# First RMSNorm of a hybrid block: its weight spread by TensorE from one row, its squares shared by two engines, the first weight chunk a transfer of its own, and warm-up matmuls set between the steps

## The chip, the cores and the metric

The kernel runs on one core of one Trainium2 chip. The metric is the device time of one execution in microseconds (us). The core has TensorE (PE; its weight loads are shown apart as PEld), VectorE (DVE), ScalarE (ACT), GpSimd (POOL) and SyncE (SP), and 16 DMA engines.

## What is computed

One streaming-encoder block on 256 tokens of width 1024 (D), all in float32. Cut to what matters:

```python
h = rmsnorm(x, g_mix)                 # x * rsqrt(mean(x*x) + eps) * g_mix
u = h @ w_in                          # w_in 1024 x 5128
cb, cc, cx, q, k, v, fl, gc, ga = split_cols(u)
y_conv = short_gated_conv(cb, cc, cx, conv_w) @ w_conv_o
y_attn = forgetting_attention(q, k, v, log_sigmoid(fl + b_f)) @ w_attn_o
x = x + (sigmoid(gc) * y_conv + sigmoid(ga) * y_attn) @ w_out
h2 = rmsnorm(x, g_ffn)
x = x + moe_ffn(h2, ...)              # top 4 of 32 experts, 12 MB of weights each
return rmsnorm(x, g_final)
```

## The kernel before

The program is written engine by engine: each engine has its own list of instructions in a fixed order, and they meet at semaphores. There is no scheduler, so the order on an engine is the order in the code.

**First norm.** `x` comes as two transfers of 128 tokens (`x_loaded[t]`), then `g_mix` as one transfer that writes the 4 KB row to all 128 partitions (`g_mix_b`, 512 KB). ACT squares each half row and sums it (`squares`), DVE adds the two sums, ACT takes the root, DVE the reciprocal (`root_of`), and DVE makes `h_tok = x * rstd * g_mix` in halves of 512 columns.

**Turning h.** `turn_h(t)` on PE transposes `h_tok` in 128x128 blocks into PSUM banks 4 to 7, four blocks to a bank, each bank signalled by `h_turned`. ACT copies a bank as the high part `hT[0]` (`hT_high`), DVE subtracts to get the low part `hT[1]` (`hT_low`). Matmuls run in a fast format that keeps a part of float32, so each product is made of three: high by high, low by high, high by low.

**Mixer.** `w_in` and the branch weights are worked off in 112 chunks of 128 rows by 512 columns (`CHUNKS`). SP loads uses of 1 MB (four chunks) into a ring of 16 slots. For each chunk, ACT makes the high part (`high_part`), DVE the low part (`low_part`, for chunk 0 POOL), and PE runs `products(c)`: for a `w_in` chunk whose result lies feature by token, 12 matmuls of 128x256. ACT and DVE work up to four chunks ahead (`NSPLIT`). A slot is loaded again once `low_ready` says that its chunks are used. Chunk 0 needs `low_ready` at 1. On DVE that signal stands behind the third low part of h:

```python
for i in range(4):
    if i == 3:
        dve.wait_ge(first_low_ready, 1)
        dve.engine_nop().then_inc(low_ready, 1)
    dve.wait_ge(hT_high, i + 1)
    ... hT[1] = ps[4 + i] - hT[0] ...   # .then_inc(hT_low, 1)
```

**Experts.** The weights of all 32 experts (12 MB each) stream through the same ring. Each load waits until PE has used its slot (`gu_freed`, `down_freed`). The first loads of experts wait for mixer chunks.

**Warm-up.** PE has nothing to do until `h_tok` exists. `stay_warm(bank, n)` runs n bf16 matmuls of 256 columns on the identity, whose results nobody reads: `WARM_UP` = 36 of them at the start, 8 more between `turn_h(1)` and chunk 0.

## Time and profile before

| | us |
|---|---|
| median of 3 runs | 1132.7 (1132.38 to 1132.84) |
| the profiled execution | 1132.0 |
| its span, first to last instruction | 1130.3 |
| PE busy | 1048.0 (93%) |
| DVE busy | 300.1 (27%) |
| ACT busy | 229.6 (20%) |
| POOL busy | 72.6 (6%) |
| DMA, mean over the span | 386 GB/s |

The span is the time from the first to the last instruction. A busy share is an average over stages that differ: the first 14 us are the norm, the mixer runs to about 196 us, and the experts fill the rest.

### The profile page before, as it was taken

Reading aid. Unit: us, or ns where it says so; the run is one execution under the profiler, and the core shown is the slowest. Engines: PE = TensorE matmul, PEld = TensorE weight load, DVE = VectorE, ACT = ScalarE, POOL = GpSimd, SP = SyncE. Lnnn points to the kernel's source line nnn. Section 1 sums busy time; section 2 is a strip of 40 time slices with the busy share of each in tenths; the row PEclk is TensorE's granted clock in tenths of the full one; section 3 lists DMA queues with packets and bytes.
Section 4 is the critical chain, followed back from the end, with each engine's and each line's share of the span. In section 5 each row is a group of like instructions: output and inputs, shape, how many; then the busy total and the mean of one; then the engine's idle time right before and its main releaser. Section 6 shows DMA issues by size and latency. Waiting matters only on the chain.

```text
span 1130.3 us, 14001 instructions
## 1 busy us (share of the span) xinstructions
PE 1048.0 (93%) x5704; PEld 525.9 (47%) x5704; DVE 300.1 (27%) x617; ACT 229.6 (20%) x532; POOL 72.6 (6%) x106
## 2 busy tenths in 40 slices
PE   8999999999999989989999879999998998989995
PEld 7988997444343333333333333343333333334442
DVE  5467666412121212121212121112121212111211
ACT  5456544311111111111110001111111111111112
POOL 3043722000000000000000000000000000000000
PEclk9999999999999999999999979999999999999998
DMA  9983545899999999999999999999999999999985
GB/s 318 387 321 113 214 164 213 313 426 428 428 429 428 428 428 430 428 429 429 428 430 429 429 429 427 429 427 428 429 429 429 429 428 427 430 429 427 428 364 206
DMA packets 43636, 436.80 MB, mean 386 GB/s; under 512 B 5328, under 2 KB 5328, under 8 KB 18896
## 3 DMA queue, kind: packets, MB, share of 16 engines
q1 hardware_dynamic: 43152, 435.23, 92.4%
q0 software_dynamic: 448, 1.06, 0.3%
q8 instruction: 26, 0.43, 0.2%
q14 instruction: 10, 0.08, 0.0%
HBM read 435.23 MB, written 1.05 MB: 386 GB/s over the span
## 4 chain that ended last, share of the span: by engine, by line
PE 54%; DMA 38%; DVE 4%; ACT 2%; issue 1%; POOL 0%; SPq 0%; DVEq 0%; ACTq 0%
DMA ring<-in_w_down 38%; PE ps L1426 19%; PE ps L1446 16%; PE ps L1223 9%; PE ps L1380 3%; PE ps L1215 2%; PE ps L1411 1%; DVE w_low L875 1%; PE ps L1389 1%; PE ps L1434 1%; DMA g_mix_b<-in_g_mix 1%; ACT act_T L792 1%; ACT p_sb L753 1%; PE ps L1547 1%; DVE p_sb L983 0%
## 5 line engine op out<-in xcount | busy, mean ns | idle before, releaser
L1426 PE MATMUL ps<-ring,xsT 128*64 128x512 f32 x2048 | 453.3, 595 | 2.5 <-DVEq L1170 2.5
L1446 PE MATMUL ps<-ring,act_T 128*64 128x512 f32 x1024 | 242.3, 625 | 59.6 <-DMA ring<-in_w_down 51.4
L1426 PEld LDWEIGHTS ps<-ring,xsT 128*64 128x64 f32 x2048 | 146.1, 137 | 275.6 <-issue 269.8
L1446 PEld LDWEIGHTS ps<-ring,act_T 128*64 128x64 f32 x1024 | 73.8, 143 | 206.3 <-issue 137.5
L1079 DVE TENSOR_SCALAR glu<-ps 128x512 f32<-128x512 f32 x32 | 22.1, 692 | 369.5 <-PE ps L1426 369.5
L1090 DVE SCALAR_TENSOR_TENSOR ys_low<-ps,slot_gate,ys_high 128x512 fp32r<-128x512 f32 x32 | 24.0, 751 | 352.8 <-ACT ys_high L796 352.8
L788 ACT ACTIVATE sig<-glu 128x512 f32<-128x512 f32 x32 | 20.2, 630 | 440.6 <-DVE glu L1079 440.6
L1223 PE MATMUL ps<-hT,w_high 128*128 128x256 f32 x576 | 108.5, 288 | 0.6 <-DVEq L920 0.4
L875 DVE TENSOR_TENSOR w_low<-ring,w_high 128x512 fp32r<-128x512 f32 x111 | 87.4, 803 | 55.5 <-ACT w_high L661 55.1
L1223 PEld LDWEIGHTS ps<-hT,w_high 128*128 128x128 f32 x576 | 89.3, 191 | 2.0 <-issue 0.9
L661 ACT CAST w_high<-ring 128x512 fp32r<-128x512 f32 x112 | 67.9, 619 | 69.8 <-PE ps L1223 58.9
L1223 PE MATMUL ps<-hT,w_low 128*128 128x256 f32 x288 | 81.4, 283 | 0.0
L796 ACT ACTIVATE ys_high<-ps,slot_gate 128x512 fp32r<-128x512 f32 x32 | 22.0, 687 | 284.8 <-PE ps L1446 284.8
L1380 PEld LDWEIGHTS ps<-pick,x_res 128*128 128x128 f32 x544 | 66.6, 196 | 27.3 <-issue 26.0
L1380 PE MATMUL ps<-pick,x_res 128*128 128x128 f32 x544 | 72.9, 288 | 0.5 <-DVE pick L1056 0.5
L1223 PEld LDWEIGHTS ps<-hT,w_low 128*128 128x128 f32 x288 | 55.0, 191 | 0.0
L775 ACT ACTIVATE xsT<-ps,g_ffn_row 128x128 f32<-128x128 f32 x136 | 38.8, 369 | 26.0 <-PE ps L1380 26.0
L1411 PE MATMUL ps<-ys_high,back 64*128 64x512 f32 x132 | 29.5, 442 | 3.4 <-DVE ys_low L1090 3.4
L1411 PE MATMUL ps<-ys_low,back 64*128 64x512 f32 x132 | 26.2, 391 | 0.0
L1389 PE MATMUL ps<-ident,act_sb 128*128 128x128 f32 x128 | 24.0, 310 | 0.0
L1389 PEld LDWEIGHTS ps<-ident,act_sb 128*128 128x128 f32 x128 | 17.9, 209 | 13.0 <-DVE act_sb L1085 10.5
L1085 DVE SCALAR_TENSOR_TENSOR act_sb<-lin,swi 128x512 f32<-128x512 f32 x32 | 22.2, 693 | 3.6
(239 smaller groups left out, 630.4 us busy)
## 6 DMA issues: line engine op xcount, KB each, us to landing
ring<-in_w_gate_up SPq DMA_DIRECT2D x128, 2048.0 KB, 26.8
ring<-in_w_down SPq DMA_DIRECT2D x63, 2048.0 KB, 23.8
ring<-in_w_in SPq DMA_DIRECT2D x20, 1024.0 KB, 14.2
ring<-in_w_out SPq DMA_DIRECT2D x4, 1024.0 KB, 4.9
ring<-in_w_conv_o SPq DMA_DIRECT2D x2, 1024.0 KB, 14.0
ring<-in_w_attn_o SPq DMA_DIRECT2D x2, 1024.0 KB, 14.0
ring<-in_w_down SPq DMA_DIRECT2D x2, 1024.0 KB, 7.9
x_res<-in_x SPq DMA_DIRECT2D x2, 512.0 KB, 3.7
```

What stands on the lines that cost most here:

```text
L661: act.copy(w_high[c % NSPLIT][:, :], chunk_in_ring(c)).then_inc(high_ready, 1)
L775: ins = act.activation(xsT[parity][:, 4 * half + k, :], bank[:, P * k:P * k + P], ACT.Copy, scale=g_ffn_row[:, i, j:j + 1])
L875: dve.tensor_tensor(w_low[c % NSPLIT][:, :], chunk_in_ring(c), w_high[c % NSPLIT][:, :].bitcast(F32), ALU.subtract).then_inc(low_ready, 1)
L1085: dve.scalar_tensor_tensor(out=act_sb[:, :], in0=lin[:, :], scalar=1.0, in1=swi[:, :], op0=ALU.add, op1=ALU.mult)\
L1090: dve.scalar_tensor_tensor(out=ys_low[:, :], in0=ps[7][:, :], scalar=slot_gate[:, parity, b:b + 1], in1=ys_high[:, :].bitcast(F32), op0=AL ...
L1215: ins = pe.matmul(group_bank(g, t)[:, :], act_part, w_part[:, :], start=(k == 0 and i == 0), stop=False, skip_group_check=True)
L1223: ins = pe.matmul(bank, w_part[:, cols], act_part[:, k, :], start=(k == 0 and i == 0 and m % 2 == 0), stop=False, skip_group_check=True)
L1380: ins = pe.matmul(bank[:, P * k:P * k + P], rows, pick[:, t, :], start=(t == 0), stop=(t == NT - 1))
L1389: ins = pe.transpose(bank[:, P * c:P * c + P], column, ident[:, :])
L1411: ins = pe.matmul(ps[2 * t + half][:, :], back[parity][rows, b, P * t:P * t + P], part[rows, :], start=False, stop=False, skip_group_check ...
L1426: ins = pe.matmul(bank[lo:lo + 64, :], xsT[parity][:, k, stationary], ring[:, s, 512 * g:512 * g + 512], start=(k == 0), stop=(k == KD - 1))
L1446: ins = pe.matmul(ps[7][64 * half:64 * half + 64, :], act_T[:, lo:lo + 64], w[:, 512 * half:512 * half + 512], start=(k == 0), stop=(k == ...
```

## The change

- `g_mix` comes as one row of 4 KB on one partition (`g_mix_row`), by a DMA that ACT issues as its first instruction. PE spreads it: two matmuls of a row of ones by half of the row, 128x512 in float32, into banks 2 and 3 (`gmix_spread`). `h_tok` reads the weight from PSUM. POOL fills `ones` ahead of `ident` for it.
- The squares of the first 128 tokens are shared: ACT takes the first half row, DVE the second. ACT takes both halves of the others.
- Chunk 0 of `w_in` is a transfer of its own (256 KB, `first_loaded`); the rest of that slot is a second one. ACT makes its high part ahead of the copies of the turned h, not after the second.
- `WARM_UP` is 10, not 36. PE's list is now: 10 warm-up matmuls, the two spreading matmuls, 4 warm-up, `turn_h(0)`, 5 warm-up, `turn_h(1)`, 4 warm-up, chunk 0.
- In chunk 0 the 12 matmuls run as four high by high, four with the low part of the weight, four with the low part of h; PE waits for `hT_high` at 3 ahead of them and for `hT_low` at 3 ahead of the last four.

```diff
--- before.py
+++ after.py
 PROJ_USE = {"yc": 2 * W_IN_GROUPS, "ya": 2 * W_IN_GROUPS + 2, "x": 2 * W_IN_GROUPS + 4}
 CHUNKS = [(g, k) for g, (kind, _, _) in enumerate(GROUPS) for k in range(4 if kind in ("yc", "ya") else KD)]
 NCHUNK = len(CHUNKS)
-WARM_UP = 36
+WARM_UP = 10
 NSPLIT = 4
 
 PAIRS = HEADS // 2
...
         cc = at("cc", "cc", 0, [P, 4, SEQ])
         u_pad = at("u_pad", "u", 0, [P, 4, SEQ + 2])
         zT = [at("zT0", "cc", 0, [P, 4, SEQ], F32R), at("zT1", "u", 0, [P, 4, SEQ], F32R)]
-        g_mix_b = at("g_mix_b", "gc", 0, [P, D])
+        g_mix_row = at("g_mix_row", "gc", 0, [1, D])
         conv_s = at("conv_s", "gc", 0, [P, 4, SEQ])
         conv_t = at("conv_t", "gc", 4 * KB, [P, 4, SEQ])
         gate_c = at("gate_c", "gc", 0, [P, KD, SEQ])
         gate_a = at("gate_a", "ga", 0, [P, KD, SEQ])
-        square0 = at("square0", "ga", 0, [P, 512])
+        square0 = [[at(f"square0_{t}{half}", ("ga", "att")[t], 2 * KB * half, [P, 512]) for half in range(2)]
+                   for t in range(NT)]
         square1 = at("square1", "att", 0, [P, 512])
         square2 = at("square2", "w", 0, [P, 512])
 
...
         def _(sp):
             for t in range(NT):
                 sp.dma_start(x_res[:, t, :], x[0, P * t:P * t + P, :]).then_inc(x_loaded[t], 16)
-                if t == 1:
-                    sp.dma_start(g_mix_b[:, :], spread(g_mix, D)).then_inc(gmix_loaded, 16)
             for u in range(MIXER_USES):
                 if u == 2:
                     sp.dma_start(w_fl[:, :, :], w_in_k[:, :, FORGET_COL:FORGET_COL + HEADS]).then_inc(small_loaded, 16)
                     sp.dma_start(bf_b[:, :], spread(b_f, HEADS)).then_inc(small_loaded, 16)
                     sp.dma_start(taps[:, :, :], conv_w).then_inc(small_loaded, 16)
                     sp.dma_start(br_b[:, :], spread(b_router, E)).then_inc(small_loaded, 16)
+                if u == 0:
+                    sp.dma_start(in_slot(0, 4)[:, 0, :], mixer_source(0)[:, 0, :]).then_inc(first_loaded, 16)
+                    sp.dma_start(in_slot(0, 4)[:, 1:4, :], mixer_source(0)[:, 1:4, :]).then_inc(slot_loaded[0], 16)
+                    continue
                 if u >= NSLOT:
                     sp.wait_ge(low_ready, chunks_done(u - NSLOT))
                 sp.dma_start(in_slot(u, 2 if u >= 2 * W_IN_GROUPS else 4), mixer_source(u)).then_inc(slot_loaded[u % NSLOT], 16)
...
 
             all_of(warm[:, :], 1.0)
             pool.nop().then_inc(warm_made, 1)
+            all_of(ones[:, :], 1.0)
             all_of(ident[:, :], 0.0)
             select(ident[:, :], ALU.not_equal, 1.0, 0, -1, 1)
             pool.nop().then_inc(consts_made, 1)
-            all_of(ones[:, :], 1.0)
             all_of(upto[:, :], 1.0)
             select(upto[:, :], ALU.is_ge, 0.0, 0, 1, -1)
             all_of(below[:, :], 1.0)
...
 
             def squares(which, t, half, scratch):
 
-                done = 4 * which + (2 * t + half if which != 1 else 2 * half + t)
+                done = 4 * (which - 1) + (2 * t + half if which != 1 else 2 * half + t)
                 if done:
                     act.wait_ge(squares_summed, done)
                 row = ps[2 * t + half][:, :] if which == 2 else x_res[:, t, 512 * half:512 * half + 512]
...
 
             def high_part(c):
 
-                if c == 0 or use_of(c) != use_of(c - 1):
+                if c == 0:
+                    act.wait_ge(first_loaded, 16)
+                elif c == 1 or use_of(c) != use_of(c - 1):
                     u = use_of(c)
                     act.wait_ge(slot_loaded[u % NSLOT], 16 * (u // NSLOT + 1))
                 if c >= NSPLIT:
...
                 ins.then_inc(bank_read_s, 1)
 
 
+            act.dma_start(g_mix_row[:, :], g_mix.rearrange("(a n) -> a n", a=1)).then_inc(gmix_loaded, 16)
             load_table(ACT.Sqrt, 0)
             for t in range(NT):
                 act.wait_ge(x_loaded[t], 16)
-                for half in range(2):
-                    squares(0, t, half, square0)
+                for half in range(t + 1):
+                    act.activation(square0[t][half][:, :], x_res[:, t, 512 * half:512 * half + 512], ACT.Square,
+                                   accum_out=ss[:, 0, t, half:half + 1]).then_inc(x_by_scalar, 1)
                 root(0, t)
+            high_part(0)
             for i in range(4):
                 act.wait_ge(h_turned, i + 1)
                 t, kk = i // 2, i % 2
                 act.copy(hT[0][:, 4 * kk:4 * kk + 4, P * t:P * t + P],
                          ps[4 + i][:, :].rearrange("p (k n) -> p k n", k=4)).then_inc(hT_high, 1)
-                if i == 1:
-                    high_part(0)
 
             for c in range(1, NCHUNK + NSPLIT + 1):
                 if c < NCHUNK:
...
 
             def root_of(which, t):
 
-                dve.wait_ge(squares_summed, 4 * which + 2 * t + 2)
+                dve.wait_ge(squares_summed, 4 * (which - 1) + 2 * t + 2)
+                finish_root(which, t)
+
+            def finish_root(which, t):
                 dve.scalar_tensor_tensor(out=rstd[:, which, t:t + 1], in0=ss[:, which, t, 0:1], scalar=EPS * D,
                                          in1=ss[:, which, t, 1:2], op0=ALU.add, op1=ALU.add).then_inc(sumsq_ready, 1)
                 dve.wait_ge(root_ready, NT * which + t + 1)
...
                                   ALU.subtract).then_inc(mlow_ready, 1)
 
 
-            for t in range(NT):
-                root_of(0, t)
-                dve.wait_ge(gmix_loaded, 16)
+            dve.wait_ge(x_loaded[0], 16)
+            row = x_res[:, 0, 512:1024]
+            dve.scalar_tensor_tensor(out=square0[0][1][:, :], in0=row, scalar=1.0, in1=row, op0=ALU.mult, op1=ALU.mult,
+                                     accum_out=ss[:, 0, 0, 1:2]).then_inc(x_by_vector, 1)
+            dve.wait_ge(x_by_vector, 1)
+            for t in range(NT):
+                dve.wait_ge(x_by_scalar, 2 * t + 1)
+                finish_root(0, t)
                 for half in range(2):
                     cols = slice(512 * half, 512 * half + 512)
+                    dve.wait_ge(gmix_spread, half + 1)
                     dve.scalar_tensor_tensor(out=h_tok[:, t, cols], in0=x_res[:, t, cols], scalar=rstd[:, 0, t:t + 1],
-                                             in1=g_mix_b[:, cols], op0=ALU.mult, op1=ALU.mult).then_inc(h_ready, 1)
+                                             in1=ps[2 + half][:, :], op0=ALU.mult, op1=ALU.mult).then_inc(h_ready, 1)
             for i in range(4):
                 if i == 3:
                     dve.wait_ge(first_low_ready, 1)
...
                         for i, (act_part, w_part) in enumerate(((high, wh), (high, wl), (low, wh))):
                             ins = pe.matmul(group_bank(g, t)[:, :], act_part, w_part[:, :], start=(k == 0 and i == 0),
                                             stop=False, skip_group_check=True)
+                elif c == 0:
+                    passes = ((wh, a[0]), (wl, a[0]), (wh, a[1]))
+                    for i, (w_part, act_part) in enumerate(passes):
+                        if i == 2:
+                            pe.wait_ge(hT_low, 3)
+                        for m in range(4):
+                            bank = group_bank(g, m // 2)[:, SEQ * (m % 2):SEQ * (m % 2) + SEQ]
+                            ins = pe.matmul(bank, w_part[:, P * m:P * m + P], act_part[:, k, :],
+                                            start=(i == 0 and m % 2 == 0), stop=False, skip_group_check=True)
                 else:
                     for m in range(4):
                         bank = group_bank(g, m // 2)[:, SEQ * (m % 2):SEQ * (m % 2) + SEQ]
...
 
             pe.wait_ge(consts_made, 1)
             stay_warm(ps[0], WARM_UP)
-            for t in range(NT):
-                turn_h(t)
-            stay_warm(ps[2], 8)
+            pe.wait_ge(gmix_loaded, 16)
+            for half in range(2):
+                pe.matmul(ps[2 + half][:, :], ones[0:1, :], g_mix_row[:, 512 * half:512 * half + 512],
+                          start=True, stop=True).then_inc(gmix_spread, 1)
+            stay_warm(ps[0], 4)
+            turn_h(0)
+            stay_warm(ps[0], 5)
+            turn_h(1)
+            stay_warm(ps[0], 4)
             for c in range(NCHUNK):
                 g, k = CHUNKS[c]
-                if c in (0, KD // 2):
-                    pe.wait_ge(hT_low, 3 if c == 0 else 4)
+                if c == 0:
+                    pe.wait_ge(hT_high, 3)
+                if c == KD // 2:
+                    pe.wait_ge(hT_low, 4)
                 kind, half, _ = GROUPS[g]
                 if kind == "yc" and half == 0 and k % 2 == 0:
                     pe.wait_ge(zlow_ready, k // 2 + 1)
```

PE's list at the start of the program, of the kernel before (names: `ps` is PSUM, `ident` the identity; hT_60 is the high part of h, hT_61 the low one, w_high_52 and w_low_56 the parts of chunk 0; in brackets the semaphores that an instruction waits for):

```order
L1297 MATMUL ps<-ident 128x256 [waits consts_made]
L1297 MATMUL ps<-ident 128x256 x35
L1198 MATMUL ps<-ident,h_tok 128x128 [waits h_ready]
L1198 MATMUL ps<-ident,h_tok 128x128 x3
...
L1297 MATMUL ps<-ident 128x256 x8
L1223 MATMUL ps<-hT_60,w_high_52 128x256 [waits low_ready,hT_low]
L1223 MATMUL ps<-hT_61,w_high_52 128x256
L1223 MATMUL ps<-hT_60,w_low_56 128x256
```

The same place of PE's list in the changed kernel:

```order
L1325 MATMUL ps<-ident 128x256 [waits consts_made]
L1325 MATMUL ps<-ident 128x256 x9
L1331 MATMUL ps<-g_mix_row,ones 128x512 [waits gmix_loaded]
L1331 MATMUL ps<-g_mix_row,ones 128x512
L1325 MATMUL ps<-ident 128x256 x4
L1217 MATMUL ps<-ident,h_tok 128x128 [waits h_ready]
...
L1325 MATMUL ps<-ident 128x256 x5
...
L1243 MATMUL ps<-hT_60,w_high_52 128x256 [waits low_ready,hT_high]
L1243 MATMUL ps<-hT_60,w_high_52 128x256 x3
L1243 MATMUL ps<-hT_60,w_low_56 128x256 x4
L1243 MATMUL ps<-hT_61,w_high_52 128x256 [waits hT_low]
```

Between the first warm-up and the transposes of h there now stand the two spreading matmuls, the warm-up matmuls are spread over four places, and the wait for the low part of h has moved behind eight of chunk 0's matmuls, while the wait for `low_ready` still stands ahead of all.

DVE's list at the start of the changed kernel, up to the third low part of h (L943) and the signal of `low_ready` behind it (the row ISA):

```order
L925 SCALAR_TENSOR_TENSOR square_01_79,ss<-x_res 128x512 [waits x_loaded0]
L880 SCALAR_TENSOR_TENSOR rstd<-ss 128x1 [waits x_by_scalar,x_by_vector]
L883 RECIPROCAL rstd<-rstd 128x1 [waits root_ready]
L934 SCALAR_TENSOR_TENSOR h_tok<-x_res,rstd,ps 128x512 [waits gmix_spread,dve_step]
L934 SCALAR_TENSOR_TENSOR h_tok<-x_res,rstd,ps 128x512 [waits gmix_spread]
L880 SCALAR_TENSOR_TENSOR rstd<-ss 128x1 [waits x_by_scalar]
...
L943 TENSOR_TENSOR hT_61<-ps,hT_60 128x4x128 [waits hT_high] x3
L939 ISA [waits first_low_ready]
L943 TENSOR_TENSOR hT_61<-ps,hT_60 128x4x128 [waits hT_high]
```

DVE's list has gained the square in front, each half of `h_tok` waits for its half of the spread weight, and the rows behind are in the order of before.

## Rows read from the trace of the kernel before

**Rows 1.** The page: the chain that ended last, by engine.

```profile
PE 54%; DMA 38%; DVE 4%; ACT 2%; issue 1%; POOL 0%; SPq 0%; DVEq 0%; ACTq 0%
```

**Rows 2.** Stretches of PE: from:to, us, busy (instructions), PEclk, DMA share, GB/s.

```profile
13.68:25.20 11.52, 11.52 (x96) 1.00 0.96 354
...
666.70:671.30 4.60, 4.60 (x7) 0.50 1.03 438
676.30:680.10 3.80, 3.73 (x10) 0.50 0.99 423
...
225.00:250.00 25.00, 24.25 (x126) 1.00 1.01 429
350.00:650.00 300.00, 272.90 (x1348) 0.97 1.01 429
```

**Rows 3.** What SP's queue waited for: us in total, times, longest.

```profile
SPq L436 <- PE ps L1446: 423.2, 61, 24.0
SPq L433 <- PE ps L1426: 378.9, 116, 18.9
SPq L433 <- DVE w_low L875: 95.0, 8, 17.7
```

**Rows 4.** That chain in its first 16 us: start, us, what.

```profile
1.70 6.53 DMA g_mix_b<-in_g_mix
...
8.34 1.41 DVE h_tok L915 x2
...
10.30 1.42 DVE h_tok L915 x2
11.71 1.80 DVE hT L924 x3
13.51 0.04 DVEq L920
13.54 0.14 issue
13.68 2.38 PE ps L1223 x18
```

**Rows 5.** Instructions in order of time at the start: start, us, what.

```profile
4.11 0.63 ACT L646 ACTIVATE square<-x_res 128x512 f32<-128x512 f32 x1 [1.83 <-DMA x_res<-in_x]
5.62 0.16 DVE L867 SCALAR_TENSOR_TENSOR rstd<-ss 128x1 f32<-128x1 f32 x1 [5.62 <-ACT square L646]
6.05 0.16 DVE L870 RECIPROCAL rstd<-rstd 128x1 f32<-128x1 f32 x1 [0.27 <-ACT rstd L651]
1.88 7.03 PE L1297 MATMUL ps<-ident 128*128 128x256 bf16 x36 [1.88 <-POOLq L531]
1.93 0.20 POOL L521 MEMSET ones<- 128x128 f32 x1 [0.15 <-POOL ident L524]
2.19 0.20 POOL L521 MEMSET upto<- 128x128 f32 x1
11.11 1.32 PE L1198 MATMUL ps<-ident,h_tok 128*128 128x128 f32 x8 [0.63 <-DVE h_tok L915]
11.77 0.42 PEld L1198 LDWEIGHTS ps<-ident,h_tok 128*128 128x128 f32 x4 [0.24 <-DVE h_tok L915]
11.80 1.25 ACT L691 CAST hT<-ps 128x512 fp32r<-128x512 f32 x2
11.22 0.62 ACT L661 CAST w_high<-ring 128x512 fp32r<-128x512 f32 x1
```

**Rows 6.** DMA issues: what, engine, xcount, KB each, median us to landing.

```profile
x_res<-in_x SPq DMA_DIRECT2D x2, 512.0 KB, 3.7
bf_b<-in_b_f SPq DMA_DIRECT2D x1, 4.0 KB, 9.7
g_ffn_col<-in_g_ffn_cols POOLq DMA_DIRECT2D x1, 4.0 KB, 2.7
```

**Rows 7.** Matmuls by line: xcount, ns min/median/max, first and last start.

```profile
L1297 PE MATMUL ps<-ident x28: 392/417/417, 1.9 to 7.6; 128*128 128x256 bf16 x28
L1297 PE MATMUL ps<-ident x8: 273/273/273, 12.3 to 13.0; 128*128 128x256 bf16 x8
L1547 PE MATMUL ps<-bias_down,routeT x6: 774/1056/1056, 666.4 to 670.4; 32*128 32x512 f32 x6
L1426 PE MATMUL ps<-ring,xsT x8: 1061/1061/1116, 676.4 to 679.0; 128*64 128x512 f32 x8
L1426 PE MATMUL ps<-ring,xsT x54: 590/592/593, 680.5 to 692.1; 128*64 128x512 f32 x54
```

**Rows 8.** DVE groups: line, what, xcount, busy us, mean ns, idle before.

```profile
L1090 DVE SCALAR_TENSOR_TENSOR ys_low<-ps,slot_gate,ys_high 128x512 fp32r<-128x512 f32 x32 | 24.0, 751 | 352.8 <-ACT ys_high L796 352.8
L915 DVE SCALAR_TENSOR_TENSOR h_tok<-x_res,rstd,g_mix_b 128x512 f32<-128x512 f32 x4 | 2.8, 749 | 2.2 <-DMA g_mix_b<-in_g_mix 2.1
```

More of the change, by code:

```diff
@@ L276, in build @@
         h_ready = sem("h_ready")
+        x_by_scalar = sem("x_by_scalar")
+        x_by_vector = sem("x_by_vector")
+        gmix_spread = sem("gmix_spread")
+        first_loaded = sem("first_loaded")
         bank_read_v = sem("bank_read_v")
@@ L475, in _ @@
             sp.wait_ge(merged_ready, 4)
-            sp.wait_ge(squares_summed, 2 * NT * 2)
+            sp.wait_ge(squares_summed, NT * 2)
             sp.wait_ge(logits_ready, 1)
@@ L624, in _ @@
             pool.dma_start(bias_down[:, :], b_down).then_inc(bdown_loaded, 16)
-            pool.wait_ge(squares_summed, 2 * NT * 2)
+            pool.wait_ge(squares_summed, NT * 2)
             pool.memset(table[:, :, :, E:TCOLS], 0.0).then_inc(cleared, 1)
@@ L996, in _ @@
             dve.tensor_copy(partial[:, :], ps[7][:, 0:SEQ]).then_inc(partial_ready, 1)
-            dve.wait_ge(squares_summed, 2 * NT * 2)
+            dve.wait_ge(squares_summed, NT * 2)
             for t in range(NT):
```

## The prediction

> **What bounds the kernel now.** I read the chain that ended last first. It is PE and DMA almost alone [rows 1]: PE through the mixer and the first experts, then waits for expert weights. Next the stretches: from 225 us on the DMA engines move 429 GB/s at a share of 1.01, so the expert stream is full and can't be made up or hurried later [rows 2]. Then what SP's queue waited for, which says when that stream begins: its expert loads wait for PE's matmuls (423.2 and 378.9 us in total), and the first eight for DVE's low parts of mixer chunks (95.0 us) [rows 3], which follow `chunk_used`, and so PE. So each us by which the first product starts earlier or later moves the whole stream and the end by about one us. The same holds of a us that PE gains or loses in the products just behind it, since PE runs them back to back (96 in 11.52 us, 0.120 each [rows 2]). What counts is the time until PE has the first chunks behind it.
>
> The chain's first 16 us show how that time is made up [rows 4]: the transfer of `g_mix_b` to 8.23; two halves of `h_tok` on DVE from 8.34; the second root; two more halves from 10.30; three low parts of h from 11.71 to 13.51; the signal behind them on DVE's queue; and PE's first product at 13.68. From 8.34 on DVE is never idle except for the root. The root of the first 128 tokens had its reciprocal at 6.05 [rows 5], so the transfer of the weight cost 2.1 us.
>
> **The change part by part.** I follow each engine until the first product.
>
> *Removed: the 512 KB transfer.* The spread weight now needs the 4 KB row and PE. When does the row land? A 4 KB transfer with nothing beside it took 2.7 us to land, one behind other transfers of its own queue 9.7, and x's own transfers 3.7 [rows 6]. Issued at about 0.8 us it lands at 3.5, or with x at 4.5 to 5.0. I take 3.5 to 4.3, since it has a queue of its own. [...]
>
> *PE's list.* `ones` is filled ahead of `ident`: 0.26 us (from 1.93 to 2.19) [rows 5], so PE starts at 2.14 and not at 1.88. The first matmuls run at the low clock: 28 of 36 have 0.417 us and a distance of 5.7 / 27 = 0.21, which is 256 columns at 1.2 GHz; those at 12.3 have 0.273 [rows 7]. Ten take 2.1 us, to 4.26. The spread is two float32 matmuls of 128x512 at the low clock. The nearest row is L1547, of 32 rows, with two records per matmul: six records start from 666.4 to 670.4, 0.8 us apart, the first distance a short one as the level fell in it [rows 7]; the granted clock there is 0.50 [rows 2]. I take 0.85 for a record. So 1.7 us each: the first half is done at 5.96 (readable by 6.2), the second at 7.67 (7.9). At the high clock it would be half (L1426 has 0.592 against 1.061 [rows 7]). These are the bounds, 1.7 and 3.4 us for both; I take 3.4, as PE had only 2.1 us of work before. Then 4 warm-up, to 8.52. Transposes of h: four loads in 0.42 at the high clock [rows 5], 0.105 each; at the low clock between that and 0.21. I take 0.21: eight take 1.7, to 10.2. Five warm-up, to 11.26. First half of `turn_h(1)` to 12.1, second half to 12.94, four warm-up to 13.79.
>
> *DVE's list.* Its square of half a row costs at most what ACT's costs and is over by 5.0; with the root 0.6 later `rstd` is there at about 5.7, not 6.2. That gain is hidden, since the spread is ready at 6.2 only. `h_tok` reads PSUM: a like instruction with PSUM as source takes 751 ns against 749 [rows 8], so nothing. First half 6.25 to 7.0. Second half waits for the spread until 7.9, ends 8.65. Root 0.55, then the other two halves 1.42 [rows 4]: 9.2 to 10.6. Three low parts and the signal 1.96 [rows 4]: the product at 12.6 if DVE alone set it, 1.1 us early. But PE is behind DVE now: the third bank is full at 12.1. Before, from the first transpose at 11.11 to ACT's copy at 11.80 were 0.69, of which 0.42 transposes [rows 5], so the copy begins 0.27 behind them, at 12.37; copy 0.62, low part 0.62, signal 0.17: 13.8. PE's own list reaches chunk 0 at 13.79. Both give **13.8, that is +0.1 us.**
>
> *High parts in front.* Nothing: chunk 0 still waits for `low_ready` ahead of its first matmul, and DVE signals that behind the third low part of h, as before. If it were gone, one low part (0.62) would be saved.
>
> *First chunk's own transfer, and its high part earlier.* Nothing: ACT's high part at 11.22 stood idle for no transfer [rows 5]; it is now done by about 10, POOL's low part of it follows, well under the 13.8. SP's one more issue and ACT's issue of the row lie ahead of x's landing, where ACT sat idle for 1.83 us [rows 5].
>
> *The clock behind 13.8.* Before, PE ran matmuls without a break from 1.88 and the level rose after 6.0 us of it, well ahead of the product. The other rise that I can place: low from 666.7, and through all of L1547's thin matmuls; L1426 starts at 676.37 and is at the high level from 680.2, 3.9 us on [rows 2, 7]. Now PE runs full 128-row work without a break only from the last warm-up matmuls at 12.94. With 3.9 to 6.0 us from there the rise comes at 16.8 to 18.9, so the products run low for 3.0 to 5.1 us. A product matmul takes 0.21 instead of 0.120, so 0.43 of that is lost: 1.3 to 2.2 us. I take 1.7, between two ends that are equally near.
>
> **Sum:** +0.1 + 1.7 = +1.8 us. On the profiled execution (span 1130.3, itself 1132.0) that is 1133.8; its own time was 0.7 below the median of the runs, so 1134.5 (1134.1 to 1135.0).
>
> **The rivals.**
>
> *The clock rises ahead of the products.* The warm-up matmuls and transposes from 7.67 on leave PE no gap; if they bring the rise, at 11.5 to 13.7, the product starts at 13.3 to 13.8 and runs high. -0.4 to +0.1: 1132.6. For it: before, the high level held over 7.9 to 13.7, with gaps. Against it: it took 6.0 us of nothing but matmuls to get there.
>
> *The thin matmuls count too*, and the level rises as before at about 7.9, or sooner. Then transposes and warm-up take half, and DVE's 12.6 decides, or 11.8 if the second spread is fast: -1.1 to -1.9, 1130.8 to 1131.6. Against it: L1547 ran from 666.7 on without a rise.
>
> *The spread costs nothing to wait for.* Everything then moves with `h_tok` from 8.34 to 5.75: -2.6, 1130.1. Against it: 1.7 us per matmul, and PE's list.
>
> *The clock stays low longer*, the slower side: if the 6.0 us start only with the products, the rise is at 19.8 and 2.6 us are lost, +2.7: 1135.4. It is slower by over 0.2% from a rise at 18.8 on. For it: a row that lands at 5.0 shifts everything by 0.7 too.
>
> **How the numbers follow.** The forecast 0.42; rise ahead of the products 0.22; thin matmuls count 0.13; spread for nothing 0.06; low for longer 0.17. 0.2% is 2.3 us, about what a measurement tells from no change here: 1130.4 and 1135.0. Faster: the third rival and a bit of the second, 0.08. Slower: the last rival and the top of the forecast, 0.22. The same: 0.70. The range reaches from within the second rival to just over the last one's value, 1131.0 to 1135.7, and leaves out some 0.16.
>
> **What would show it.** Matmuls of the spread with starts 0.85 apart, from 4.3 to 7.7; the second half of `h_tok` at 7.9; transposes of the first 128 tokens from 8.5, with starts 0.21 apart; the first product at 13.8 behind DVE's signal; the first products 0.21 apart, and 0.12 only from 17 to 19. I am wrong if the level is high at the first product, if the thin matmuls are cheap, or if the transposes keep their pace at the low level (then the product comes at 12.9 and the time is 1 us less).

## The result, and the profile after

| | kernel before | changed kernel |
|---|---|---|
| time, median | 1133.87 us (1131.94 to 1136.96) | 1136.05 us (1135.13 to 1137.11) |
| profiled execution: span | 1130.3 us | 1134.7 us |

The ratio is 1.0018 with a 95% interval of 1.0012 to 1.0025: about 2.0 us slower (1.4 to 2.8). The sum on record said +1.8. In this comparison the kernel before stood at 1133.87 and not at 1132.7, so the time of 1136.05 lies outside the range of 1131.0 to 1135.7 although the shift is close to the one forecast. That closeness is luck: the trace gives the shift another cause.

The page after, its chain by engine, answers to [rows 1]: DMA is 2 points lower and PE 3 higher. That is no sign of the change, as a second trace of the kernel before has PE 58% and DMA 34%; it shows which waits for weights ended last.

```profile
PE 57%; DMA 36%; DVE 3%; ACT 2%; issue 1%; POOL 0%; SPq 0%; DVEq 0%; POOLq 0%; ACTq 0%
```

The chain of the changed kernel up to 16 us (start, us, what) answers to [rows 4]. It was a transfer and DVE; now it is one unbroken list of PE's, from 2.15 to the first product at 14.28:

```profile
2.15 2.31 PE ps L1325 x10
4.46 3.71 PE ps L1331 x4
8.17 0.96 PE ps L1325 x4
9.13 1.71 PE ps L1217 x8
10.84 1.07 PE ps L1325 x5
11.90 1.71 PE ps L1217 x8
13.61 0.65 PE ps L1325 x4
...
14.28 1.67 PE ps L1243 x12
```

In order of time (start, us, engine, line), the same stretch with its waits answers to [rows 5]. L1331 is the spread, L934 the halves of `h_tok`, L1217 the transposes, L703 and L943 high and low part of h:

```profile
0.79 0.52 ACTq L691 DMA_DIRECT2D g_mix_row<-in_g_mix  x1
4.07 0.69 DVE L925 SCALAR_TENSOR_TENSOR square<-x_res 128x512 f32<-128x512 f32 x1 [4.07 <-DMA x_res<-in_x]
4.39 3.78 PE L1331 MATMUL ps<-g_mix_row,ones 1*128 1x512 f32 x4
5.33 0.16 DVE L883 RECIPROCAL rstd<-rstd 128x1 f32<-128x1 f32 x1 [0.27 <-ACT rstd L658]
6.58 0.75 DVE L934 SCALAR_TENSOR_TENSOR h_tok<-x_res,rstd,ps 128x512 f32<-128x512 f32 x1 [1.08 <-PE ps L1331]
8.21 0.75 DVE L934 SCALAR_TENSOR_TENSOR h_tok<-x_res,rstd,ps 128x512 f32<-128x512 f32 x1 [0.88 <-PE ps L1331]
8.92 1.91 PE L1217 MATMUL ps<-ident,h_tok 128*128 128x128 f32 x8
9.49 1.41 DVE L934 SCALAR_TENSOR_TENSOR h_tok<-x_res,rstd,ps 128x512 f32<-128x512 f32 x2
...
11.70 1.91 PE L1217 MATMUL ps<-ident,h_tok 128*128 128x128 f32 x8
12.79 0.59 ACT L703 CAST hT<-ps 128x512 fp32r<-128x512 f32 x1 [1.33 <-PE ps L1217]
13.41 0.69 DVE L943 TENSOR_TENSOR hT<-ps,hT 128x512 fp32r<-128x512 f32 x1 [1.23 <-ACT hT L703]
14.28 0.71 PE L1243 MATMUL ps<-hT,w_high 128*128 128x256 f32 x4
```

The row's transfer costs nothing and both halves of the weight come from PE, 1.6 us apart. DVE waits 1.08 and 0.88 us for them. The first product is 0.60 us later than before. It runs fast at once, four matmuls in 0.71 us. The warm-up matmuls ahead of it, up to 13.83, start 0.213 us apart, the products from 14.47 on 0.12; between them, at 13.93, begins the trace's first record of TensorE's granted clock, at 1.00 of full speed. Ahead of it the trace has no record. That the clock is low there is read from the distance, which is 0.213 us too where a record says 0.50 (9.2 to 14.9 us in the run with 18 warm-ups). "The level" below is this clock's, and it rises where a record at 1.00 begins; warm-up matmuls start 0.213 us apart ahead of that in the two traces of the kernel before, and 0.109 behind it.

How the 0.60 travels is read by comparing the same matmul of the two traces, counted from the end of PE's list, so that both name the same work: +0.60 us at 25 us, +0.65 at 200, +0.77 at 375, +0.94 at 500, +0.49 at 600, +2.29 at 690 and +1.71 at 1100. The 1.5 us that come at 664 to 690 come and go from one execution to another (below). The last step is new. The last eight matmuls (L1447 after, L1411 before), first in the trace before, then in that of the changed kernel:

```profile
1121.52 0.50 PE L1411 MATMUL ps<-ys_high,back 64*128 64x512 f32 x2 [2.46 <-DVE ys_low L1090]
1121.85 0.40 PE L1411 MATMUL ps<-ys_low,back 64*128 64x512 f32 x2
1122.08 0.40 PE L1411 MATMUL ps<-ys_high,back 64*128 64x512 f32 x2
1122.31 0.41 PE L1411 MATMUL ps<-ys_low,back 64*128 64x512 f32 x2
```

```profile
1123.72 0.50 PE L1447 MATMUL ps<-ys_high,back 64*128 64x512 f32 x2 [1.56 <-DVE ys_low L1109]
1124.06 0.39 PE L1447 MATMUL ps<-ys_low,back 64*128 64x512 f32 x1
1126.23 0.49 PE L1447 MATMUL ps<-ys_low,back 64*128 64x512 f32 x1 [1.79 <-issue]
1126.23 0.86 PE L1447 MATMUL ps<-ys_high,back 64*128 64x512 f32 x2
```

Behind the third of eight PE stands still for 1.79 us, and "issue" says for nothing that the profile shows: no engine, no transfer of data. Nothing runs on PE behind these eight, and ACT's squares of the last norm wait for them, so the end moves by all of it (by the same matmul: +2.20 just ahead of the pause, +4.2 to +4.6 behind it, +4.4 at the end; that is more than the 2.0 of the whole comparison, as this execution of the kernel before, 1132.0, ran 1.9 under its median).

The wait ahead of these eight must be read with care too. In the trace before, the profile puts 2.46 us down to DVE, but DVE had been done at 1120.57. What ended last is the branch over the loop of extra tasks, an instruction of PE's own sequencer that these eight stand behind. First DVE's row and the branch before (its nanoseconds, then its start), then the branch after:

```profile
1119.82 0.75 DVE L1090 SCALAR_TENSOR_TENSOR ys_low<-ps,slot_gate,ys_high 128x512 fp32r<-128x512 f32 x1 [10.66 <-ACT ys_high L796]
L1566 PEldq COMPARE_BRANCH  x1: 3425/3425/3425, 1117.9 to 1117.9; - x1
...
L1602 PEldq COMPARE_BRANCH  x1: 3365/3365/3365, 1119.8 to 1119.8; - x1
```

Before, the branch ended at 1121.37 and the first matmul came 0.15 later, 0.95 behind DVE. After, it ended at 1123.14, ahead of DVE's 1123.66, and cost nothing. The change touches nothing within a thousand microseconds of the new pause. But it takes 17 of PE's instructions away ahead of it: by the trace's records, of which each matmul of the spread has two (four for both), 43 in place of 60 stand before the first product. The counts of matmuls below are such records.

### The profile page after: what moved, and what is told of

It is laid out like the page before. It is cut to its first block, busy times and chain, and to the rows that moved or that the text cites. A ratio compares the mean times of both kernels' runs of the same rounds, so it can differ in the third digit from the quotient of the medians.

```text
span 1134.7 us, 13968 instructions
## 1 busy us (share of the span) xinstructions
PE 1054.5 (93%) x5687; PEld 527.7 (47%) x5687; DVE 297.8 (26%) x619; ACT 229.2 (20%) x530; POOL 72.7 (6%) x106
## 4 chain that ended last, share of the span: by engine, by line
PE 57%; DMA 36%; DVE 3%; ACT 2%; issue 1%; POOL 0%; SPq 0%; DVEq 0%; POOLq 0%; ACTq 0%
DMA ring<-in_w_down 36%; PE ps L1462 20%; PE ps L1482 16%; PE ps L1251 9%; PE ps L1416 3%; PE ps L1234 2%; PE ps L1447 2%; PE ps L1425 1%; DVE w_low L888 1%; PE ps L1583 1%; ACT act_T L802 1%; PE ps L1470 1%; ACT p_sb L763 1%; PE ps L1325 0%; PE ps L1434 0%
## 5 line engine op out<-in xcount | busy, mean ns | idle before, releaser
L1482 PE MATMUL ps<-ring,act_T 128*64 128x512 f32 x1024 | 244.8, 630 | 58.1 <-DMA ring<-in_w_down 49.1
L888 DVE TENSOR_TENSOR w_low<-ring,w_high 128x512 fp32r<-128x512 f32 x111 | 83.9, 771 | 58.7 <-ACT w_high L670 58.7
L1447 PE MATMUL ps<-ys_high,back 64*128 64x512 f32 x132 | 30.0, 445 | 2.5 <-DVE ys_low L1109 2.5
L1447 PE MATMUL ps<-ys_low,back 64*128 64x512 f32 x132 | 27.0, 394 | 1.8 <-issue 1.8
```

The source lines that it names most:

```text
L888: dve.tensor_tensor(w_low[c % NSPLIT][:, :], chunk_in_ring(c), w_high[c % NSPLIT][:, :].bitcast(F32), ALU.subtract).then_inc(low_ready, 1)
L1447: ins = pe.matmul(ps[2 * t + half][:, :], back[parity][rows, b, P * t:P * t + P], part[rows, :], start=False, stop=False, skip_group_check ...
L1482: ins = pe.matmul(ps[7][64 * half:64 * half + 64, :], act_T[:, lo:lo + 64], w[:, 512 * half:512 * half + 512], start=(k == 0), stop=(k == ...
```

## The experiments

All ran beside the kernel before on the same chip. "Before" is the median of the kernel before in that comparison, "PE" the number of matmuls against it, and "start" the time of the first product (13.68 in its first trace). "Pause at the end" tells whether PE paused inside the last eight matmuls.

| run | time | before | ratio, 95% | PE | start | pause at the end |
|---|---|---|---|---|---|---|
| before again | 1133.11 | 1133.14 | 1.0002 [0.9991, 1.0012] | 0 | 13.53 | no |
| before, 10 warm-ups | 1133.87 | 1133.14 | 1.0006 [0.9997, 1.0015] | -26 | 13.86 | no |
| change, no spread | 1134.49 | 1133.14 | 1.0008 [0.9999, 1.0017] | 0 | 13.60 | no |
| change, bare list | 1134.05 | 1133.14 | 0.9999 [0.9990, 1.0008] | -30 | 12.93 | no |
| change, 6 matmuls late | 1132.89 | 1132.78 | 0.9997 [0.9988, 1.0006] | -11 | 13.87 | no |
| before, 18 warm-ups | 1134.43 | 1132.78 | 1.0012 [1.0003, 1.0021] | -18 | 14.45 | 2.18 us, behind the 4th |
| change, 512 KB by ACT | 1133.24 | 1132.78 | 1.0000 [0.9991, 1.0009] | 0 | 13.93 | no |
| the same, chunk 0 freed | 1133.07 | 1132.78 | 0.9998 [0.9990, 1.0007] | 0 | 13.46 | no |
| change again | 1135.59 | 1133.85 | 1.0020 [1.0011, 1.0029] | -17 | 13.90 | 2.06 us, behind the 3rd |
| bare list, chunk 0 freed | 1132.59 | 1133.85 | 0.9991 [0.9982, 1.0000] | -30 | 12.09 | no |
| two rows | 1131.45 | 1133.85 | 0.9979 [0.9970, 0.9988] | -24 | 11.30 | no |

**The kernel before again.** No edit.

> The kernel before, unchanged, as a second look. Theory (the start costs 0.6 us, the rest of the +2.0 us comes in later stages whose waits fall differently from one execution to the next): first product at 13.7 us again, but the end of its span differs from 1130.3 by 1 to 3 us, and the difference arises behind 375 us, in the stretches where PE waits for expert weights, in the planning step at 660 us and in the last 10 us. Rival (the stages behind the start take the same time in each execution, and the change itself lengthens them): the marks at 375, 650, 690 us and at the end repeat within 0.3 us. Ratio 1.000 in either case.

Its marks lay within 0.3 us of the first trace up to 1100 us and 1.1 us later at the last eight matmuls. So about 1 us at the end comes and goes by itself, and a single trace can't decide on less.

```profile
1.88 5.58 PE L1297 MATMUL ps<-ident 128*128 128x256 bf16 x36 [1.88 <-POOLq L531]
```

The same 36 warm-up matmuls took 7.03 us in the first trace [rows 5]. The level rose at 4.95 here and at 7.91 there, in the same program with the same list.

**Ten warm-up matmuls in the kernel before.**

```
-WARM_UP = 36
+WARM_UP = 10
```

> The kernel before with 10 warm-up matmuls at the start and not 36, nothing else. It measures what a first product at the low level of TensorE's clock costs, the 1.7 us of my prediction. Theory of the prediction: PE is idle from about 4 us until 9.1, the first product is at 13.7 to 14.2, the level rises 3.9 to 6.0 us after PE's unbroken work began at 12.3, that is at 16 to 18.5, and the time is 1.0 to 2.2 us above before. Rival (the rise comes at once): the time is within 0.5 us of before.

PE is idle for 4.8 us and then runs 16 transposes at the slow pace:

```profile
1.88 2.31 PE L1297 MATMUL ps<-ident 128*128 128x256 bf16 x10 [1.88 <-POOLq L531]
8.99 3.92 PE L1198 MATMUL ps<-ident,h_tok 128*128 128x128 f32 x16 [4.80 <-DVE h_tok L915]
12.71 1.39 PE L1297 MATMUL ps<-ident 128*128 128x256 bf16 x8
13.86 0.48 PE L1223 MATMUL ps<-hT,w_high 128*128 128x256 f32 x2
```

The eight warm-ups at 12.71 end fast, and the products run fast from the first. 26 warm-ups less cost the start 0.18 us. The level was up at 13.43, behind nothing but the transposes and the first few of these warm-ups, and not at 16 to 18.5.

**The change without the spread.** The transfer of `g_mix_b` back behind x, and PE's list of before (36, 8); squares, first chunk and order of products stay changed.

```
-WARM_UP = 10
+WARM_UP = 36
...
+                    sp.dma_start(g_mix_b[:, :], spread(g_mix, D)).then_inc(gmix_loaded, 16)
...
-                                             in1=ps[2 + half][:, :], op0=ALU.mult, op1=ALU.mult).then_inc(h_ready, 1)
+                                             in1=g_mix_b[:, cols], op0=ALU.mult, op1=ALU.mult).then_inc(h_ready, 1)
```

> The changed kernel, but the weight comes as before, as a 512 KB transfer behind x, and PE's list up to chunk 0 is that of before (36 warm-up, the transposes, 8 warm-up). Shared squares, the first chunk's transfer, the early high part and the order of chunk 0's products stay. Theory (only the spread and the warm-up matmuls between the steps moved the start): first product at 13.6 to 13.7, time within 0.4 us of before. Rival (one of the other edits costs, or gains): first product off by more than 0.3 us, or a time like the changed kernel's, 2 us above before.

The first product is at 13.60, 0.08 before the old one, and there is no pause. So the smaller parts of the change leave the start where it was. On the whole time the run says less: the interval holds 1, but it reaches from 0.1 us under the kernel before to 1.9 us above it, and a small cost of these parts is not ruled out.

**The change with a bare list**: the 4, 5 and 4 matmuls between its parts left out.

```
-            stay_warm(ps[0], 4)
...
-            stay_warm(ps[0], 5)
...
-            stay_warm(ps[0], 4)
```

> The changed kernel without the 13 warm-up matmuls between the spread, the transposes and chunk 0. PE's list is 13 x 0.21 = 2.8 us shorter, so DVE's list should decide: first product at 12.8 to 13.3 and not 14.3. Theory (those matmuls are what held the start back, but also what brought the high level of the clock by 13.9): the level now rises later, at 16 to 18, and the products run at 0.21 us until then, which costs 1.3 to 2 us; time 0 to 1 us above the changed kernel. Rival (the transposes are enough): high level at the first product and a time about 1 us below the changed kernel.

```profile
8.10 2.03 PE L1217 MATMUL ps<-ident,h_tok 128*128 128x128 f32 x8
10.29 1.76 PE L1217 MATMUL ps<-ident,h_tok 128*128 128x128 f32 x8 [0.17 <-DVE h_tok L934]
12.93 0.71 PE L1243 MATMUL ps<-hT,w_high 128*128 128x256 f32 x4 [0.87 <-DVEq L939]
```

The product comes 1.35 us sooner than in the changed kernel, and at the fast pace: the second eight transposes (1.76 against 2.03) end at it. With nothing but transposes behind the spread the level rose at 11.72, ahead of the products. In this trace the lead was given back at the end: the last 32 matmuls of the down stage took 10.00 us, partly at the low level: the granted clock was 0.50 from 1110.9 to 1117.6 (7.09 before, where it was 1.00 from 1110 to 1120). Over all runs the interval, 1 us to either side, is too wide to show a lead of 0.75.

**Six matmuls late in the changed kernel**, behind the last expert's products, where PE waits for DVE anyway.

```
             last_body()
+            pe.wait_ge(gu_read, E + 1)
+            stay_warm(ps[4], 6)
             pe.wait_ge(plan_ready, 1)
```

> The changed kernel with six warm-up matmuls more on PE behind its last matmul with expert weights, where PE waits for 1.6 us or more, and so with PE's later instructions at another place in its program. In the changed kernel's trace PE stood still for 1.79 us in the middle of its last eight matmuls, waiting for nothing, while a DMA of 16 KB of kind instruction ran. [...] Rival (the gap was a chance of one execution, and the +2.0 us lies elsewhere): time within 0.5 us of the changed kernel.

```profile
1119.51 0.83 PE L1325 MATMUL ps<-ident 128*128 128x256 bf16 x6
1122.51 0.49 PE L1447 MATMUL ps<-ys_high,back 64*128 64x512 f32 x2 [2.17 <-issue]
```

More work, and about 2 us faster than the changed kernel (ratio 0.9997 against 1.0018 and 1.0020). The start, 13.87, is that of the second trace of the change below (13.90). The pause inside the eight is gone. The 2.17 us ahead of them are the branch again: it ended at 1122.36, DVE at 1121.10.

**Eighteen warm-ups in the kernel before**: none of the change's parts, but nearly its count of matmuls, to see whether the pause comes with that count.

```
-WARM_UP = 36
+WARM_UP = 18
```

> The kernel before with 18 warm-up matmuls at the start and not 36, which makes PE's program about as much shorter as the change does (the trace of the change has 17 matmuls fewer) and leaves all else. [...]

```profile
1124.66 0.50 PE L1411 MATMUL ps<-ys_high,back 64*128 64x512 f32 x2 [1.56 <-DVE ys_low L1090]
1125.00 0.40 PE L1411 MATMUL ps<-ys_low,back 64*128 64x512 f32 x2
1127.58 0.68 PE L1411 MATMUL ps<-ys_high,back 64*128 64x512 f32 x2 [2.18 <-issue]
1128.04 0.64 PE L1411 MATMUL ps<-ys_low,back 64*128 64x512 f32 x2
```

The pause is there, one matmul later than in the change; and this program has one matmul less ahead of it. So in both programs it stands at the same place: 22 matmuls short of the number that the whole kernel before issues. This run also shows a level that rises late, at 14.99 behind a first product at 14.45, so its time holds a later start too and does not price the pause alone.

**The 512 KB transfer issued by ACT**, ahead of its table load, with PE's list of before; then **the same with chunk 0 freed** of the third low part of h.

```
-            act.dma_start(g_mix_row[:, :], g_mix.rearrange("(a n) -> a n", a=1)).then_inc(gmix_loaded, 16)
+            act.dma_start(g_mix_b[:, :], spread(g_mix, D)).then_inc(gmix_loaded, 16)
```

```
-                pe.wait_ge(low_ready, c + 1)
+                if c == 0:
+                    pe.wait_ge(first_low_ready, 1)
+                else:
+                    pe.wait_ge(low_ready, c + 1)
```

> The changed kernel with the weight again as a 512 KB transfer to all partitions, but issued by ACT as its first instruction, beside x, and PE's list up to chunk 0 as in the kernel before (36 warm-up, transposes, 8 warm-up). Theory (the weight was late only because it stood behind x, and PE's list at the low clock is what the spread added): x and the weight interleave and both are there by 6 to 7 us, h_tok starts at 6.9 to 7.4 and not 8.3, first product at 12.2 to 12.6, level of the clock high from 8 us; marks to 350 us 1.1 to 1.5 us ahead of before, and the time about 1 us below before. Rival (the transfer delays x by as much as it gains): first product at 13.5 or later.

> As the one before it, and chunk 0's products wait for POOL's low part of the weight itself instead of the signal that DVE sets behind three low parts of h. Theory (that signal is why the order of chunk 0's products could gain nothing): first product 0.3 to 0.6 us ahead of that of the kernel before it in this call, at 11.7 to 12.2. Rival (PE or ACT is the bound there already): first product at the same time.

The second queue takes from the first: x is there at 6.09 and not at 4.11, where ACT's first square starts, and `h_tok` starts at 7.55 against 8.34. What holds the products of the second kernel then:

```profile
11.99 1.27 POOL L572 TENSOR_TENSOR w_low<-ring,w_high 128x512 fp32r<-128x512 f32 x1 [0.18 <-POOL head_rows L568]
...
13.46 0.73 PE L1246 MATMUL ps<-hT,w_high 128*128 128x256 f32 x4 [0.67 <-POOLq L573]
```

POOL's low part of chunk 0 stands last in its list of constants, so it is a floor of 13.3 to 13.7 under the first product here. In the first of the two it started at 12.41 and ended at 13.68; DVE's signal waits for it, and so it held that kernel's product at 13.93 too. In the kernel before it ended at 13.23, hidden behind DVE.

**The change again.** No edit.

> The changed kernel as it is, for a second comparison. If the new wait in the last eight matmuls belongs to how many matmuls PE has issued by then (17 fewer than before), it stands at the same place again, 1.8 to 2.2 us behind the third matmul, and the time is 1.5 to 2.5 us above the kernel before; the first product comes 0.2 to 0.6 us later than 13.68. If the wait was an accident of one execution, it is gone here and the two kernels are within 0.8 us.

```profile
11.69 1.13 PE L1217 MATMUL ps<-ident,h_tok 128*128 128x128 f32 x8
...
13.90 0.71 PE L1243 MATMUL ps<-hT,w_high 128*128 128x256 f32 x4 [0.64 <-DVEq L939]
...
1121.88 0.49 PE L1447 MATMUL ps<-ys_high,back 64*128 64x512 f32 x2 [2.19 <-DVE ys_low L1109]
1122.21 0.39 PE L1447 MATMUL ps<-ys_low,back 64*128 64x512 f32 x1
1124.65 0.79 PE L1447 MATMUL ps<-ys_low,back 64*128 64x512 f32 x1 [2.06 <-issue]
```

The pause is at the same place. The start differs: the second eight transposes are fast here (1.13 against 1.91), so the level rose some 2 us sooner in the same program (11.87 against 13.93), PE's list no longer bound it, DVE did, and the product came 0.22 late instead of 0.60. In this trace the same matmul stands at +0.36 ahead of the pause and at +2.6 to +3.4 behind it.

**The bare list with chunk 0 freed** (the two edits above together).

> The change without the 4, 5 and 4 matmuls between its parts (the earlier run), and chunk 0's products wait for the first low part alone. If the products then stand on the second hT half, the first of them comes at 12.2 to 12.6; if POOL's low part of chunk 0 (done at 11.9 in the changed kernel) or DVE's third low part holds it, at 12.9 as without this edit. PE has 30 matmuls fewer than before, so no wait is expected in the last eight. Time: 0.7 to 1.3 us under the kernel before if the lead is kept, within 0.4 us of it if the products at the low clock give it back.

```profile
12.09 1.21 PE L1246 MATMUL ps<-hT,w_high 128*128 128x256 f32 x4
```

The product is 1.59 us ahead of the old one, and here it does run slow at first, 1.21 us for four. The level rose at 13.42, against 11.72 in the trace of the bare list, whose matmuls are the same up to the first product. Of the lead 0.82 is left at 25 us. This is the loss that the prediction had in mind, at 0.8 us instead of 1.7, and in another kernel. In the time, the gain is at the edge of what can be told (0 to 2.0 us).

**Two rows, a version to keep.** The weight as two halves on partitions 0 and 32, spread by matmuls on different rows of PE; 4 and 2 matmuls between; POOL's low part of chunk 0 ahead of four copies; chunk 0 freed.

```
-            act.dma_start(g_mix_row[:, :], g_mix.rearrange("(a n) -> a n", a=1)).then_inc(gmix_loaded, 16)
+            for half in range(2):
+                act.dma_start(g_mix_row[32 * half:32 * half + 1, :],
+                              g_mix.rearrange("(a n) -> a n", a=2)[half:half + 1, :]).then_inc(gmix_loaded, 16)
...
-                pe.matmul(ps[2 + half][:, :], ones[0:1, :], g_mix_row[:, 512 * half:512 * half + 512],
+                pe.matmul(ps[2 + half][:, :], ones[32 * half:32 * half + 1, :], g_mix_row[32 * half:32 * half + 1, :],
```

> The row as two halves on partitions 0 and 32, so that the two spreading matmuls lie on different rows of PE; 4 and 2 matmuls in place of 4, 5 and 4; POOL's low part of chunk 0 ahead of the other entries of its list; chunk 0 waits for the first low part alone. If matmuls on different rows run beside each other, both halves are spread by 6.2 to 6.5 and the first product comes at 11.1 to 11.6: 1.5 to 2.2 us under the kernel before. If they run one after the other, the second half is spread at 7.9 as in the change and the first product comes at 12.2 to 12.6: 0.7 to 1.3 us under it. PE has 24 matmuls fewer than before; no wait is expected in the last eight.

```profile
4.38 2.08 PE L1336 MATMUL ps<-g_mix_row,ones 1*128 1x512 f32 x4
...
7.38 1.97 PE L1219 MATMUL ps<-ident,h_tok 128*128 128x128 f32 x8
...
9.56 1.83 PE L1219 MATMUL ps<-ident,h_tok 128*128 128x128 f32 x8
11.30 0.74 PE L1248 MATMUL ps<-hT,w_high 128*128 128x256 f32 x4
```

Both halves are spread in 2.08 us, against 3.78 one behind the other: the two matmuls overlap. The first product comes at 11.30, fast, 2.38 ahead of the kernel before; 1.67 of it is left at 25 us (chunk 1 waits 0.42 us for DVE's low part). This beats both kernels: 2.4 us under the one before (1.4 to 3.4), 4.1 us under the change of the same comparison. Four things differ from the change at once, so the time of this run does not say what each is worth.

## Why the prediction was wrong in its cause, though near in size

*What bounds the kernel*: right. A shift at the first product came through the mixer and the expert stream almost unchanged (+0.60 us at 25, between +0.49 and +0.94 from there to 650).

*The 512 KB transfer and the row*: right. That the row, on a queue of its own, would be there by 3.5 to 4.3 was an estimate, from a 4 KB transfer that took 2.7 us. Its packet was moved from 1.70 to 1.87 us, ahead of x's landing at 4.07; PE took up the spread at 4.39, behind its own ten matmuls. The run with 512 KB on ACT's queue shows a cost of a second queue: x 2.0 us later. For a row of 4 KB it was too small to see (x at 4.07, 4.11 before).

*PE's list, +0.1 forecast*: right in mechanism, too small in size. Records of the spread stood 0.85 us apart, as taken from L1547, but the first took 1.02 and PE began at 4.39 and not at 4.26. So `h_tok` read at 6.58 and 8.21 (forecast 6.2 and 7.9), transposes began at 8.92 (8.5), at 0.213 us each (0.21). Each small delay stayed in a list without a gap: 14.28 against 13.8. In the second profile of the change the level rose during the list and the product came at 13.90. So this term is +0.2 to +0.6.

*High parts in front, nothing*: right as far as the kernel goes, since chunk 0 waited for DVE's signal. Freed of it, the bare list gained 0.84 (12.93 to 12.09), for which the prediction had one low part, 0.62.

*First chunk's transfer, shared squares, nothing*: right for the start (13.60 without the spread). The reciprocal came at 5.33 (forecast about 5.7, 6.05 before) and DVE then waited 1.08 for the spread.

*The clock behind 13.8, +1.7*: this is the step that failed. The level rose at 13.93 and 11.87 in the two profiles of the change, not at 16.8 to 18.9, and the products ran fast from the first: the term measured 0. I counted the time to the rise from 12.94, as if transposes and the matmuls between them were no work. The level rose within the transposes in the bare list and in the change again, and right behind them with ten warm-ups. The 1.2 GHz in the prediction is no more than 256 columns over 0.213 us, 1.2 columns per ns; the traces give the clock as a share only. I also took the 6.0 us from one trace; in the second trace of the same kernel, with the same list, the level was up at 4.95 and not at 7.91. The rival "the clock rises ahead of the products", to which 0.22 was given, was the right one on this point. It held in both profiles of the change, but the two traces of the bare list, 11.72 and 13.42, show that a list alone does not fix the time of the rise. What moves it stays open.

*What took its place* was in neither the sum nor a rival: PE's pause of 1.8 to 2.1 us in the last eight matmuls. Medians bear it out. The change with six matmuls more is 0.1 us above the kernel before; the change itself is 2.2 and 1.7 above it (2.0 and 2.3 by the ratios). So taking the pause away gave back all of it, within a scatter of some 0.5, and the later start of 0.2 to 0.6 is too small to be told apart. That +1.8 stood for a loss which was not there, while another of like size was, is luck.

What the pause is: each trace has two transfers of 16,384 bytes of the kind instruction in its last 15 us. The first lies within PE's branch over the loop of extra tasks, which takes 3.3 to 3.8 us in all thirteen traces and ends 1.35 to 1.38 us after the transfer in each of them. The second starts 0.7 to 1.2 us after the branch has ended, and where PE pauses it resumes 1.2 to 1.3 us after that one:

```
                  matmul before pause   second transfer       PE resumes
change            1124.06               1123.93 + 1.01        1126.23
change again      1122.21               1122.49 + 0.95        1124.65
before, 18        1125.00               1125.40 + 0.94        1127.58
```

The last eight matmuls lie behind this branch, as the loop takes no turn with this input. In the three traces that have the pause its place is the same, 22 matmuls short of the number that the kernel before issues. With 11 matmuls fewer, or as many as before, that place lies ahead of the branch; with 24, 26 or 30 fewer it lies behind the last matmul. None of these has a pause. The second transfer comes in them too (1122.12 + 1.36 before) but stops nothing. By this count 15 to 21 matmuls fewer would show the pause, an estimate of which only 17 and 18 were run. What stops PE inside the eight is not shown: the runs tie the pause to the count of matmuls, and the traces put its end 1.2 to 1.3 us behind a transfer of kind instruction. But the trace does not say what a transfer holds, and no run moved the last eight matmuls alone or took the branch away.

The branch has a price of its own, in the kernel before too. There it took PE 3.43 us, while the same test took ACT 0.05 and DVE 0.06 us, and PE's seven branches of its expert loops 0.08 to 0.24. In five of the thirteen traces, those whose last down matmuls were fast (before, before again, six matmuls late, chunk 0 freed behind ACT's 512 KB, change again), it ended 0.5 to 1.3 us behind DVE's `ys_low`, and the eight started 0.7 to 1.4 us behind it.

*The absolute time* missed the range because it was set on a median of three runs, 1132.7. Of the 1.55 us between the forecast 1134.5 and 1136.05, 1.17 are this base and 0.38 the shift (2.18 by the medians, 1.8 forecast). The kernel before gave 1133.87, 1133.14, 1132.78 and 1133.85 in the four comparisons. The sources of that scatter are in the traces: whether the granted clock falls to 0.50 for 3.4 us near 202 (about +1.4 us, in four of the thirteen traces, among them the freed bare list, whose lead it ate), how long it stays at 0.50 between 664 and 690 us (13.7 us in the trace of the kernel before; 17.1 and 13.7 in the two of the change, +1.5 us in the first and nothing in the second), how many of the last 32 down matmuls run low (7.09 to 10.00 us), and whether the branch ends behind DVE.

## What to carry to other kernels

Replacing a transfer by work of an engine pays only if that engine has room: here PE's list became the bound (first product at 14.28 and not 13.68), and what paid, taken together, was to shorten it (two matmuls side by side on different rows, 2.08 us against 3.78, and fewer fillers) and to free the first product of waits that it did not need. When a start is cut by a microsecond, look up the other list that ends just behind it (here POOL's constants). Where the profile puts a wait down to an engine that had long been done, look for another cause, and look up the engine's own branches: here one took 3.3 to 3.8 us just ahead of the last work. And compare the tails of two traces matmul by matmul before giving a cause to a few microseconds: a change in the count of instructions can open a pause a thousand microseconds later, and the same edit with a few instructions more or less tells whether it did.

## What was not expected of the hardware

- PE's branch over a loop that takes no turn lasted 3.3 to 3.8 us in all thirteen traces, with a 16,384-byte instruction transfer in it.
- A pause of PE of 1.8 to 2.2 us behind it that goes with how many matmuls stand ahead of it in the program: with 17 and 18 fewer it is there, with 0, 11, 24, 26 and 30 fewer it is not.
- Two float32 matmuls with one row each, on partitions 0 and 32, took 2.08 us together; both on partition 0, 3.78.
- The level can rise 2 to 3 us apart in two executions of one program (13.93 and 11.87 in the change, 7.91 and 4.95 in the kernel before).
- Transposes and fillers from 8.99 us on, after 4.8 us of rest, had the level up at 13.43, ahead of the first product at 13.86.
- 512 KB on a second queue moved x's landing from 4.1 to 6.1 us, and still let `h_tok` start at 7.55, right behind its reciprocal, instead of 8.34.
